# A hybrid decoder step on one core: sample attention gathered block by block and woven into the prompt's attention

**Trace summary.** The page is one execution under the profiler, slowest core; times in us unless marked ns, Lnnn a source line. Parts: engine busy times, 40 slices in busy tenths (PEclk is TensorE's granted clock), DMA queues, the critical chain, the costliest instruction groups (busy, mean ns, idle before and its releaser), DMA issues.

```text
span 2249.0 us, 46586 instructions
## 1 busy us (share of the span) xinstructions
PE 2062.8 (92%) x16944; PEld 1879.9 (84%) x16944; DVE 846.4 (38%) x1243; ACT 626.9 (28%) x981; POOL 643.1 (29%) x711
## 2 busy tenths in 40 slices
PE   6989989898999999999999999977777688988999
PEld 6989989898999999999999999945454345547999
DVE  4443423334433533333333333223322455655221
ACT  5211111112312421212222231144343244544221
POOL 3534444454200265556455400013222000000000
PEclk9999999999999999999999999999998899999999
DMA  9788978888745676786432434388986201003453
GB/s 282 173 175 198 198 170 188 188 183 182 168 136 141 207 190 202 191 225 146 107 94 65 107 109 113 99 279 289 317 274 229 97 30 29 15 24 105 125 141 80
DMA packets 348671, 352.61 MB, mean 157 GB/s; under 512 B 15065, under 2 KB 286610, under 8 KB 347762
## 3 DMA queue, kind: packets, MB, share of 16 engines
q1 hardware_dynamic: 296914, 212.80, 32.7%
q0 software_dynamic: 38560, 128.54, 24.6%
q10 hardware_dynamic: 13072, 9.57, 1.3%
HBM read 327.31 MB, written 40.76 MB: 164 GB/s over the span
## 4 chain that ended last, share of the span: by engine, by line
PE 65%; DMA 17%; issue 6%; DVE 4%; POOL 4%; ACT 2%; SPq 1%; DVEq 0%; POOLq 0%; ACTq 0%
PE main L369 48%; DMA block_sum<-cache_cmp_kv,block_row 12%; PE aux L1043 3%; PE main L1085 3%; PE aux L931 2%; PE main L1113 2%; DMA sel_k_b<-cache_sel_kv 2%; POOL block_sum L2097 1%; PE main L982 1%; POOL v_norm L2124 1%; DMA pool_sample_out<-pool_tail_s 1%; PE aux L943 1%; PE aux L769 1%; DVE w_lo L357 1%; PE main L1094 1%
## 5 line engine op out<-in xcount | busy, mean ns | idle before, releaser
L369 PE MATMUL main<-act_hi,w_hi 128*128 128x260 f32 x4128 | 844.6, 286 | 41.5 <-DVE w_lo L357 25.5
L369 PE MATMUL main<-act_hi,w_lo 128*128 128x260 f32 x4128 | 834.9, 284 | 0.0
L369 PE MATMUL main<-act_lo,w_hi 128*128 128x260 f32 x4128 | 833.9, 284 | 0.0
L369 PEld LDWEIGHTS main<-act_hi,w_hi 128*128 128x128 f32 x4128 | 640.4, 190 | 46.4 <-DVE w_lo L357 25.6
L369 PEld LDWEIGHTS main<-act_hi,w_lo 128*128 128x128 f32 x4128 | 640.0, 190 | 0.0
L369 PEld LDWEIGHTS main<-act_lo,w_hi 128*128 128x128 f32 x4128 | 639.8, 190 | 0.0
L357 DVE TENSOR_TENSOR w_lo<-w_raw,w_hi 128x2048 fp32r<-128x2048 f32 x129 | 295.1, 2288 | 212.5 <-ACT w_hi L352 202.4
L352 ACT CAST w_hi<-w_raw 128x2048 fp32r<-128x2048 f32 x129 | 245.8, 1905 | 249.5 <-PE main L369 205.4
L2097 POOL DMA_INDIRECT block_sum<-cache_cmp_kv,block_row x128 | 237.8, 1858 | 244.5 <-DMA block_sum<-cache_cmp_kv,block_row 229.6
L2224 POOL DMA_DIRECT2D sel_v<-cache_sel_kv x120 | 64.8, 540 | 388.4 <-issue 269.6
L1366 ACT COPY sel_k_t<-aux 128x512 f32<-128x512 f32 x160 | 88.8, 587 | 124.5 <-PE aux L931 124.3
(11 more groups left out here) (295 smaller groups left out, 1675.3 us busy)
## 6 DMA issues: line engine op xcount, KB each, us to landing
w_raw<-w_in_odd SPq DMA_DIRECT2D x56, 1024.0 KB
w_raw<-w_in_even SPq DMA_DIRECT2D x39, 1024.0 KB
sel_v<-cache_sel_kv POOLq DMA_DIRECT2D x120, 256.0 KB, 3.9
w_raw<-w_out_even SPq DMA_DIRECT2D x16, 1024.0 KB
sel_k_a<-cache_sel_kv SPq DMA_DIRECT2D x64, 256.0 KB, 5.3
sel_k_b<-cache_sel_kv SPq DMA_DIRECT2D x64, 256.0 KB, 5.2
w_raw<-w_out_odd SPq DMA_DIRECT2D x16, 1024.0 KB
win_kv_sample_out<-state_win_kv SPq DMA_DIRECT2D x8, 2044.0 KB, 11.5
```

The costliest lines, as they stand in the source:

```text
L369: ins = nc.tensor.matmul(MP[:, slot, b, 0:HALF], w_[:, slot, k, :], x_[:, k, b * HALF:(b + 1) * HALF], start=(k == 0 and q == 0), stop=(k ...
```

**Timings so far.**

| | us |
|---|---|
| median of three runs | 2257.39 (2255.51 to 2267.41) |
| the profiled execution | 2250.66 |
| its span, first to last instruction | 2249.0 |
| PE busy | 2062.8 (92%) |
| DVE, ACT, POOL busy | 846.4, 626.9, 643.1 |
| projections up to the samples' attention | 0 to 1463 |
| the samples' attention | 1463 to 1765 |
| the prompt's attention | 1765 to 2044 |
| output projection | 2044 to 2249 |

**Task.**

```python
s_c = einsum('btgrd,bngd->bgrtn', q, kc_blk) * scale     # means of 64-token blocks
p_c = masked_softmax(s_c, cmp_ok);  o_c = einsum('bgrtn,bngd->btgrd', p_c, vc_blk)
imp = where(blk <= cur, where(forced, 1e4, p_c.sum(axis=2)), -1)   # per KV group
top_v, top_i = top_k(imp, 16)                            # 16 blocks of 64 rows
k_sel, v_sel = gather(ks_g, top_i), gather(vs_g, top_i)
o_s = masked_softmax(q @ k_sel * scale, sel_ok) @ v_sel  # selected branch
o_w = masked_softmax(q @ kw * scale, w_ok) @ vw          # last 512 positions
o = gate0 * o_c + gate1 * o_s + gate2 * o_w              # then o * silu(z) @ w_out
```

**Modification.**

**Samples.** The ranks of the 30 free blocks (VectorE) are turned into the row numbers of the 13 chosen blocks of each sample and KV group, `IDXR`. A chosen block is one DMA of 64 rows by 128 columns of keys and the same of values (64 KB), with its row read from `IDXR` to a register. SP loads those of KV groups 0 and 1, POOL those of 2 and 3, in four parts `SKV[0..3]` of two key tiles each. A sample has 8 tiles of chosen keys and 4 of the window in place of 20, three score blocks in place of five, and no bias. A part is free for the next sample when its values are multiplied (`pv_done`).

**Weaving.** The loops over samples and KV groups are gone: the 128 units of the prompt are written out, and each 16 of them (steps u = 0 to 15) carry one sample. Steps 3, 4, 8, 9, 10 and 11 turn two key tiles each, 6, 10 and 12 score, 11 and 14 turn the probabilities, 15 and the next 0 multiply with the values. Scores of the prompt go two units ahead, in two banks of `aux`; the samples use the other two.

**Around it.** The first weight tile of the output projection is loaded and split within the attention. The query scale moves into an earlier copy. The pooling tails have two buffers with a semaphore each.

```diff
-            spread[KV * smp + g, smp, 32 * g:32 * g + 32] = 1.0
...
-        TLP, o = at("pool_tail", o, [PAD, P])
+        TLP, o = at("pool_tail", o, [PAD, 2, P])
...
+        def block_load(queue, s, g, r, s_):
+            row = queue.value_load(IDXR[0:1, (4 * s + g) * NSEL_FREE + r:(4 * s + g) * NSEL_FREE + r + 1],
+                                   min_val=0, max_val=NPHYS * P - 64)
+            p0 = 64 * (r % 2)
+            queue.dma_start(SKV[r // 4][p0:p0 + 64, (r // 2) % 2, :, g * P:(g + 1) * P],
+                            sel_rows[bass.ds(row, 64), :, g * P:(g + 1) * P]).then_inc(s_, 16)
...
+        KEY_STEP = {3: 0, 4: 1, 8: 2, 9: 3, 10: 4, 11: 5}
```

SP, the load of silu(z) for a head and the loads of a sample (`free_pairs` waits, from the second sample on, until `pv_done` is at least 4 s - 3 + a):

```diff
+            def gate_load(h):
+                if h >= 2:
+                    sp.wait_ge(sem("o_used"), h - 1)
+                nc.sync.dma_start(SZH[:, h % 2], szT_scr[h]).then_inc(sem(f"sz_landed{h % 2}"), 16)
...
+            for s in range(NS):
+                if s == 0:
+                    sp.wait_ge(sem("chain_pe"), 4)
+                    window_half(nc.sync, 0, KWK, 0, sem("kwk_landed"))
+                else:
+                    gate_load(2 * s)
+                for a in range(4):
+                    free_pairs(sp, s, a)
+                    for r in range(4 * a, min(4 * a + 4, NSEL_FREE)):
+                        for g in range(2):
+                            block_load(nc.sync, s, g, r, sem(f"ks_landed{a}"))
+                    if a == 0 and s:
+                        gate_load(2 * s + 1)
...
+                if s < NS - 1:
+                    sp.wait_ge(sem("k_turned"), 12 * s + 4)
+                    window_half(nc.sync, s + 1, KWK, 0, sem("kwk_landed"))
```

TensorE, the list of steps:

```diff
+            for w in range(UNITS + 5):
+                s, u, i = w // 16, w % 16, w // 32
+                blk, j = w // 4 - 1, w % 4
+                if w >= 12 and w % 8 == 4:
+                    finish((w - 12) // 8)
+                if u == 6 and w < UNITS:
+                    sample_scores(s, 0)
+                if u == 10 and w < UNITS:
+                    sample_scores(s, 1)
+                if u == 12 and w < UNITS:
+                    sample_scores(s, 2)
+                if w + 2 < UNITS:
+                    score(w + 2)
+                if keys_at(w) is not None:
+                    turn_keys(w, s, keys_at(w))
+                if u == PROB_STEP and w < UNITS:
+                    turn_selected(w, s)
+                if blk >= 0 and j and blk < UNITS // 4:
+                    values(blk, j)
+                if w < UNITS:
+                    turn_probs(w)
```

ScalarE, in the even layer, and after it in the attention:

```diff
-                wait(act, sem("tail_out"), 32 * (2 * i + e) + 32)
-                nc.scalar.copy(TLP[:], X[0:PAD, 0, 0:P]).then_inc(sem("tail_first"), 1)
+                wait(act, sem(f"tail_out{e}"), 32 * i + 16)
+                nc.scalar.copy(TLP[:, e], X[0:PAD, 0, 0:P]).then_inc(sem("tail_first"), 1)
...
+            for w in range(UNITS):
+                s, u = w // 16, w % 16
+                if u in KEY_STEP:
+                    keys_out(w, s, KEY_STEP[u])
+                if w + 2 < UNITS:
+                    exp4(w + 2)
+                probs_out(w)
...
+                if w == UNITS - 4:
+                    split_hi(act, N_ODD_OUT, (N_ODD_OUT // 2, N_ODD_OUT % 2))
```

VectorE, in the attention:

```diff
+            for w in range(UNITS + 6):
+                s, u, i = w // 16, w % 16, w // 32
+                if w + 2 < UNITS:
+                    max4(w + 2)
+                if w + 1 < UNITS:
+                    scale4(w + 1)
...
+                if w >= 13 and w % 8 == 5:
+                    gate_head((w - 13) // 8)
```

More of the change, by code:

```diff
@@ new lines, in _, with keys_at, score @@
+            pe.wait_ge(evac[1], (N_ODD_OUT - 2) // 2 + 2)
+            pe.wait_ge(sem("oc_ready"), 4)
+            pe.wait_ge(sem("attn_ready"), 2)
+            def keys_at(w):
+                return KEY_STEP.get(w % 16) if 0 <= w < UNITS else None
+            def score(w):
+                h, br, j = unit(w)
+                if w >= 2:
+                    pe.wait_ge(sem("p4_exp"), w - 1)
+                nc.tensor.matmul(X[:, w % 2, 0:(j + 1) * P], A[:, h, j * P:(j + 1) * P],
+                                 KTS[:, br, h // REP, 0:(j + 1) * P], start=True, stop=False)
+                nc.tensor.matmul(X[:, w % 2, j * P:(j + 1) * P], IDB[:], CAB[:], start=False,
+                                 stop=True).then_inc(sem("s4_done"), 1)
@@ new lines, in sample_scores @@
+            def sample_scores(s, b):
+                n = 512 if b < 2 else SELN - 512
+                pe.wait_ge(sem("k_evac"), 12 * s + 4 * b + 4)
+                if b == 0:
+                    pe.wait_ge(sem("qp_ready"), 1)
+                    pe.wait_ge(sem("os_done"), s)
+                elif b == 1:
+                    pe.wait_ge(sem("win_exp"), s + 1)
+                else:
+                    pe.wait_ge(sem("wp_evac"), s + 1)
+                for g in range(KV):
+                    ins = nc.tensor.matmul(X[32 * g:32 * g + 32, max(b, 1) + 1, 0:n], QP[:, s, g, :], SKT[:, g, 0:n],
+                                           start=True, stop=True)
+                ins.then_inc(sem("sc_done"), 1)
```

986 lines of the change are left out of this document (457 added, 529 removed).

**Forecast.** Waits and slow clock in the attention, then the even layer's waits, were where time could be won: 2249.0 - 105 - 31 = 2113, 2115 with 1.7 around the span, plus half of 6.7 gives 2118 us, range 2060 to 2175.

**After the run.** The edit saved 5.5% of the run time.

| | before | after |
|---|---|---|
| median of the runs, us | 2256.45 (4 runs, 2255.2 to 2267.41) | 2133.61 (4 runs, 2130.46 to 2137.69) |
| span of the profiled execution, us | 2249.0 | 2132.4 |
| up to the attention's first score | 1462.6 | 1432.8 |
| the attention, to the first matmul of the output projection | 586.1 | 498.9 |
| output projection | 200.3 | 200.7 |

The ratio is 0.9446 [0.9413, 0.948]. The forecast was 2118, with a range of 2060 to 2175. The attention gave back 87 us, where 105 were forecast, and the even layer and what follows it 29.8, where 31 were.

A forecast was written before the change was run, and what follows sets the result against it.

The forecast's parts named there:

- The hold: Woven attention, steps 9 and 10: PE waits some 12.6 us a sample for key blocks, SP's queue being held by silu(z).
- The cadence: SP's block loads: issued 1.16 us apart, as for the same instructions before, with 0.33 us for the DMA instruction.
- The landing: SP's last block of part 2: lands 2.5 us after issue, bounds 1.9 to 3.9.
- The read: SP's block issue: most of the 0.83 us besides the DMA is the row-number read, with a floor of about 600 ns.
- PE's work: Woven attention, 16 steps with one sample: 42.4 us of work plus 3.5 of waits, 46 us unheld.
- The clock after a hold: PE after each sample's hold: 1.5 us added for the slow clock after an idle stretch.
- The tails and the even layer: Even layer: second pooling tail buffer ends ACT's store waits, four gains of 7.8 us, 31 us in all; bounds 31 and 12.
- Rival 1: Attention: SP does not hold, POOL's queue limits at 51 us a cycle, time 2055; chance 0.15.
- Rival 2: Attention: transfers, not issues, limit; 68 us a cycle and 2174, or 66 and about 2160; chance 0.09.
- Rival 3: Attention: two banks make every unit wait 0.7 us for its exponential; 2160 to 2185; chance 0.14.
- Rival 4: SP's row-number read or 64-partition block is slow; slower than before from 2.4 us a block; chance 0.04.
- Rival 5: Even layer: tail buffers win nothing because POOL becomes its limit; 2137, inside the forecast's own range.

The follow-up runs named there:

- experiment 7: Changed kernel with only the window and prompt-value loads moved away from the last blocks; silu(z) load and new row stay: 2131.98 us, ratio 0.9462.
- experiment 8: Changed kernel with four row numbers read by one register load ahead of four block loads, on both queues: 2114.05 us, ratio 0.9355.
- experiment 1: Changed kernel with chosen blocks loaded for sample 0 only, stale for samples 1 to 7: 2018.49 us, ratio 0.893.
- experiment 2: Kernel before with two pooling tail buffers, their semaphores and the v-row waits that go with them, nothing else: 2224.71 us, ratio 0.983.
- Experiment 3: Changed kernel with SP's silu(z) load after all blocks of the sample, not between parts 0 and 1: 2127.47 us, ratio 0.9416.
- experiment 5: As experiment 4, with the window loads and the prompt's values moved away from part 3's blocks: 2091.68 us, ratio 0.927 to the kernel before.
- experiment 9: Changed kernel with SP loading only keys, not values, of its chosen blocks (32 KB) in samples 1 to 7: 2123.54 us, ratio 0.9411.
- experiment 4: As Experiment 3, with the new row and forced block issued ahead of part 3's other blocks: 2128.18 us, ratio 0.9439 to the kernel before.

**Why the prediction was right, step by step.**

The sum, from the first score, by the `sz_head` loads of odd heads as marks:

| term | predicted | measured |
|---|---|---|
| first sample, and five steps of the next with the gating | 68.3 | 67.4 |
| six cycles | 360 | 375.5 (62.6 each) |
| from the last mark to the output projection | 52.8 | 56.0 |
| attention | 481 | 498.9 |
| even layer and z chain | -31 | -29.8 |

**The hold, right in place; in size with some luck.** PE was to be held 12.6 us a sample in steps 9 and 10, and is held 11.7 (81.6 / 7). The load of silu(z) stands where it was said to, its gap is 5.8 us (some 7 predicted). The size is near because errors offset each other in part: part 2 comes 3 us later after the mark than forecast, and matmuls between the two holds run 2 us longer and fill idle time. Held and slowed together, a sample is 62.6 - 46.3 = 16.3 us over the unheld one, for 14.

**The cadence, mis-sized.** The prediction took 1.16 us a block from "the same instructions". The shape was not the same, and the DMA instruction took 0.54 for 0.33. Over the six cycles blocks were 1.33 us apart in the mean, 16 x 0.17 = 2.7 us a cycle more, 16 us in six cycles. The bounds had a cadence 0.2 off in them, so the time stayed inside the range.

**The landing, mis-sized in three cycles.** From the mark to the turn of part 2 it is 23.9, 26.1, 26.2, 25.7, 23.4 and 23.4 us, for 21.6 predicted. In the second to fourth cycle part 2 is turned 4.6 to 5.6 us after its last block is issued, in the others 2.3 to 2.8 (experiment 7 has the six), for a landing of 2.5 predicted with bounds of 1.9 and 3.9. That is 1.2 us a cycle in the mean, 7 in six, and experiment 7, which moves the large loads, has 2.2 to 2.5 throughout. In the late ones POOL sends 1.5 MB some 3 to 6 us ahead of that block (second and fourth) or 1 MB 3.7 us ahead of it (third); in the others it is 1 MB, 4.7 to 5.7 us ahead. So the changed kernel has the second cause in it already; the sum had no term for it. What else makes up the 24.8 is 0.6 us more for the load of silu(z) and its gap, and 1.3 less because between 16 blocks there are 15 distances. That is 3.2 us a cycle, 19 in six. From the turn to the next mark it is 37.8 for 38.4, which gives 4 us back, and 15.5 are left.

**The read, misread.** The prediction said that most of what a block takes besides its DMA instruction is the read of the number, and that the 0.83 us agreed with a floor for that read. The 0.8 is right as a distance (1.36 - 0.54 = 0.82 here), but the read in it takes 0.27 us. The rest is the arithmetic on the row number and its checks (one instruction of 0.15 us, three of 0.05 or less) and the gaps between them. The sum went by the distance and is not touched; experiment 8 was built on the reading and got half of what it wanted from the cadence. The page DMA: Bandwidth & Descriptors of the Trainium skill gives about 600 ns as the floor of such a register load, in its section Latency and other measured facts. The trace does not agree: SP's 208 reads took 0.27 us at the median and 0.26 at least, and the measurement decides.

**PE's work, right.** 42.4 + 3.5 was 41.3 + 5.0 (experiment 1), and the unheld cycle 46.3 for 46.

**The clock after a hold, mis-sized where it doesn't end the cycle.** 1.5 predicted, 4.7 us of longer matmuls measured. About 2 of these lie between the first hold and the second (1.97, 1.49, 0.63 and 1.40 us in the rows above, at a granted clock of 1.00 about 1.09, 0.86, 0.38 and 1.06), where PE would have stood anyway. So the cycle shows them little (37.8 us from part 2's turn to the next mark in the mean, for 38.4), but experiment 1 gets them back.

**The tails and the even layer, right** (29.8 us in the trace, and experiment 2: 34 for 31).

**What is left.** The attention's 17.9 us and the even layer's 1.2 are more than the 15.6 by which 2134 missed 2118. The 3.35 us added for a profiled execution faster than the median weren't needed, since the profiled one of the changed kernel was 0.8 us above its median.

**Rival 1's price, wrong.** It said that without SP's wait the cycle is POOL's 51 us and the time 2055. Experiment 3 took the wait away and got 6 us. Two things were missing. SP's own list, with 26 blocks in 33.76 us, is then still behind POOL's. And "It ends first" was taken as if a queue that is early costs nobody anything: POOL, early, sends its window and the prompt's values just as SP's last blocks fly. Only with both removed (experiment 5) does the cycle fall, to 54.5 where nothing else disturbs, and with the batched read to 51.

**Rival 2, wrong as put, but transfers do cost.** 64 KB transfers aren't the limit (experiment 9). Beside 1 to 1.5 MB of other loads they can be late: blocks land in 2.2 us at least, 2.4 in the median and 7.6 at most, and moving those loads was worth 36 us once SP's wait was gone (experiments 4 and 5). The rival's second price has a slip: with 0.95 in place of 1.0 us the cycle is 45.6 + 19.6 = 65.2 us and the time 2154, not 66 and 2160.

**Rivals 3, 4 and 5** are refuted by experiment 1, by the 1.36 us a block (2.4 were needed), and by experiment 2.

What stays open: why the DMA instruction of a block is longer than that of a page, beyond the third that its second half explains; and which resource the late blocks share with the large loads.

**What to carry to other kernels.**

When a stall in a queue is taken away, list what the other queues send at the moment at which the freed work will fly: two causes that stand one behind the other can each measure as nearly worthless alone (6 us and none), and be worth 42 together. Give small loads that gate the tensor engine the time before a large one, and put the large one where its buffer comes free, unless it has to wait there with others behind it. And take an instruction's duration from a row with its shape: 0.33 and 0.54 us for one DMA instruction made most of this forecast's error. Look up the row of the instruction that you blame, too: a distance between two DMA instructions is not the time of the read in it (0.8 and 0.27 us).

**What the runs showed of the hardware.**

- An issue of a DMA on SP took 0.33 us for 128 x 512, 0.47 for 64 x 128 and 0.54 for 64 x 2 x 128; on POOL 0.54 and 0.60 for the first and the last.
- A read of one row number to a register took SP 0.27 us at the median of 208, and one of four numbers 0.39 at the median of 64.
- A load of one row of 4 KB landed after 3.05 us in one cycle and after 8.9 when 1.5 MB on POOL's queue and 1.3 MB on SP's went out within 4 us of it.
- Two holds close together (6.65 and 4.93 us, or only 1.80 and 3.22) went with a granted clock of 0.66 over 16 us, and of 0.75 over 20, a mix of stretches at 1.2 and at 2.4 GHz; it was 1.00 in experiment 1's cycles, without a hold.
